# Delta rule's inverse in 32x32 blocks for two chunks at a time, in a hybrid encoder layer

**Profiler page.** The page is one execution under the profiler, slowest core; times in us unless marked ns, Lnnn a source line. Parts: engine busy times, 40 slices in busy tenths (PEclk is TensorE's granted clock), DMA queues, the critical chain, the costliest instruction groups (busy, mean ns, idle before and its releaser), DMA issues. The chain is left out here.

```text
span 2977.4 us, 97388 instructions; the slowest of 8 cores (2951.5 to 2977.4 us)
## 1 busy us (share of the span) xinstructions
PE 2648.9 (89%) x36478; PEld 1742.4 (59%) x36478; DVE 1651.0 (55%) x2651; ACT 1734.8 (58%) x4052; POOL 1097.9 (37%) x992
## 2 busy tenths in 40 slices
PE   3777789998999778999999999999999999967887
PEld 1344434443444356777777777777777777743443
DVE  2566457735777435555555555666666666742222
ACT  2555469933444256767777776777777777721111
POOL 4555645414000033423343333344444444413333
PEclk9888889999999889999999999999999999979998
DMA  5544222124111352423322323123323222246665
GB/s 184 147 114 114 47 95 71 45 80 156 64 66 65 112 97 36 79 41 50 73 49 44 67 50 44 36 53 54 53 56 57 51 51 51 40 130 213 196 211 173
DMA packets 386660, 254.23 MB, mean 85 GB/s; under 512 B 256256, under 2 KB 358288, under 8 KB 385952
## 3 DMA queue, kind: packets, MB, share of 16 engines
q1 hardware_dynamic: 372224, 194.94, 28.6%
q0 software_dynamic: 13984, 53.07, 5.2%
HBM read 172.18 MB, written 75.76 MB: 83 GB/s over the span
## 5 line engine op out<-in xcount | busy, mean ns | idle before, releaser
L1487 ACT ACTIVATE sb_pT<-ps 128x384 bf16<-128x384 f32 (+1 forms) x2816 | 1133.3, 488 | 433.3 <-PE ps L1457 426.7
L1457 PE MATMUL ps<-sb_qt,sb_kT 128*128 128x384 bf16 (+1 forms) x2816 | 908.4, 324 | 49.0 <-DMA sb_vp<-v_s 25.0
L1474 PE MATMUL ps<-sb_vp,sb_pT 128*128 128x129 bf16 x8192 | 924.4, 221 | 8.9 <-issue 8.9
L1474 PEld LDWEIGHTS ps<-sb_vp,sb_pT 128*128 128x128 bf16 x8192 | 697.6, 98 | 185.4 <-issue 17.8
L1403 POOL TENSOR_TENSOR sb_Sp<-sb_St,sb_EDC 128x512 f32<-128x512 f32 x126 | 140.1, 1112 | 696.2 <-DVE sb_St L1214 696.2
L1457 PEld LDWEIGHTS ps<-sb_qt,sb_kT 128*128 128x128 bf16 x2816 | 274.4, 97 | 121.6 <-issue 64.2
L699 PE MATMUL ps<-sb_hT,sb_wbf 128*128 128x512 bf16 x1024 | 238.9, 381 | 13.9 <-POOL sb_wbf L508 13.4
L1188 DVE COPY sb_W<-ps 128x768 f32<-128x768 f32 x256 | 242.8, 948 | 0.0
L1187 DVE TENSOR_TENSOR sb_NI<-ps,sb_msk 128x256 f32<-128x256 f32 x256 | 108.6, 424 | 241.4 <-PE ps L1076 240.9
L1072 PE MATMUL ps<-sb_W 64*64 64x64 f32 x5120 | 194.2, 222 | 14.2 <-issue 13.3
L648 PE MATMUL ps<-sb_hT,sb_wbf 128*128 128x512 bf16 x768 | 185.9, 386 | 8.2 <-PEq L420 4.7
(11 more groups left out here) (208 smaller groups left out, 4316.1 us busy)
## 6 DMA issues: line engine op xcount, KB each, us to landing
sb_xt<-x SPq DMA_DIRECT2D x64, 512.0 KB, 5.0
sb_BQ<-bT_s SPq DMA_DIRECT2D x128, 192.0 KB, 6.3
sb_wst<-w_in POOLq DMA_DIRECT2D x11, 2048.0 KB, 12.0
szT_s<-sb_fst SPq DMA_DIRECT2D x128, 128.0 KB, 1.8
sb_EG<-grow_s SPq DMA_DIRECT2D x128, 128.0 KB, 4.8
sb_sz<-szT_s SPq DMA_DIRECT2D x8, 2048.0 KB, 11.6
out<-sb_yt POOLq DMA_DIRECT2D x32, 512.0 KB, 6.2
bT_s<-sb_fst SPq DMA_DIRECT2D x96, 128.0 KB, 1.8
```

The lines of the kernel that those rows point to most:

```text
L1457: pe.matmul(ps[:, hh % 3, 0:w * 128], kT[:, g, n * 128:(n + 1) * 128], qt[b % 2][:, j * w * 128:(j + 1) * w * 128], start=True, stop=True) ...
L1474: i = pe.matmul(acc(j, a), pT[hh % NP][:, hs(a)], vp[:, kt, g, 0:129], start=(kt == 0 and a == 0), stop=(kt == NT - 1 and a == w - 1))
L1487: act.activation(out=pT[hh % NP][:, 0:w], in_=ps[:, hh % 3, 0:w], func=AF.Exp, scale=SCALE).then_inc(a_p, 1)
```

**Starting point.**

- median of 3 runs: 3001.24 us (2993.57 to 3175.86)
- span of the profiled execution, slowest core: 2977.4 us
- spans of the 8 cores: 2951.5 to 2977.4 us
- TensorE busy: 2648.9 us (89%)
- VectorE busy: 1651.0 us (55%)
- ScalarE busy: 1734.8 us (58%)
- GpSimd busy: 1097.9 us (37%)

**Computes.**

```python
k_beta = k * beta[..., None]
lower = jnp.where(strict, jnp.einsum('...id,...jd->...ij', k_beta, k) * decay, 0.0)
t_mat = lower + jnp.eye(CHUNK, dtype=lower.dtype)          # 64 x 64, unit lower triangular
rhs = jnp.concatenate([v * beta[..., None], k_beta * jnp.exp(g)[..., None]], axis=-1)
sol = lax.linalg.triangular_solve(t_mat, rhs, left_side=True, lower=True, unit_diagonal=True)
u, w = sol[..., :dv], sol[..., dv:]
...
def step(state, inp):
    v_new = uc - wc @ state
    o = qc @ state + ac @ v_new
    state = state * dc + kc.T @ v_new
```

**Patch.** The inverse is done for two chunks (cp = 0, 1) at once. Each 64x64 triangular matrix is split into 32x32 blocks; the two diagonal blocks of each head, direction and chunk are inverted as powers with one level less, four levels and a final product, in 32x32 tiles of TensorE (cp 0 in tiles (r, r), cp 1 in tiles (r, r^2)). Two merge products (m1, m2) then make the off-diagonal block. An inverse takes the units of two steps, four in each. The scan runs two steps behind instead of one, with nine units per step instead of eleven; the masked q-k product (IN) is kept as 64x64 blocks instead of in a zero-padded 128x128 matrix, so its product is eight matmuls instead of four; BQ has five buffers instead of three; w_out is staged one row block at a time instead of four. Costs in `delta_costs` are set anew. ScalarE's and GpSimd's operations of each chunk are the same, one step further ahead or behind.

```diff
-UNITS = (("n0", "z1"), ("l1",), ("z2",), ("l2",), ("z3",), ("l3",), ("z4",), ("l4",), ("kt",), ("l5", "kk"), ("l6", "z5"))
+INVERSE = (("n0", "l1", "l2", "l3"), ("l4", "l5", "m1", "m2"))
+UNITS = (("z1", "i0"), ("z2",), ("i1",), ("z3",), ("i2",), ("z4",), ("kt",), ("kk", "i3"), ("z5",))
...
+        A = [T("A%d" % i, [128, 2, 4, 64], F32) for i in range(2)]
+        W = [T("W%d" % i, [128, 2, 4, 3, 32], F32) for i in range(2)]
+        NI = [T("NI%d" % i, [128, 2, 4, 32], F32) for i in range(2)]
+        XS = T("XS", [128, 2, 384], F32)
+        PT = T("PT", [128, 2, 4, 32], F32)
+        Fbd = T("Fbd", [128, 2, 4, 128], BF16)
+        e32 = T("e32", [128, 64], F32)
+        IN = [T("IN%d" % i, [128, 4, 64], BF16) for i in range(5)]
...
+        XB = ps[:, 5:7, :]
+        XY = XB[:, :, 0:384].rearrange("p c (h k i) -> p c h k i", h=4, k=3)
+        XF = XB[:, :, 0:256].rearrange("p c (h i) -> p c h i", h=4)
+        XR = XB[:, :, 256:384].rearrange("p c (h i) -> p c h i", h=4)
+        XQ = XB[:, :, 384:512].rearrange("p c (h i) -> p c h i", h=4)
+        SF = XS[:, :, 0:256].rearrange("p c (h i) -> p c h i", h=4)
+        SR = XS[:, :, 256:384].rearrange("p c (h i) -> p c h i", h=4)
...
-        PAIRS = (((0, 0), (1, 2)), ((0, 1), (1, 3))), (((1, 0), (0, 2)), ((1, 1), (0, 3)))
-        byslot = lambda a: a.rearrange("p (i b) x -> p b i x", b=2)
-        slots = lambda a: a.rearrange("p (b i) x -> p b i x", b=2)
-        eye = msk[:, 0:1, :].to_broadcast([128, 4, 64])
+        quarter = lambda r: slice(32 * r, 32 * r + 32)
+        sub = lambda b: slice(32 * b, 32 * b + 32)
+        firsts = lambda cc: [(2 * p + way(cc, p), 1 - way(cc, p)) for p in range(2)]
+        eye = e32[:, 0:32].unsqueeze(1).unsqueeze(1).to_broadcast([128, 2, 4, 32])
...
+            def n0(n):
+                pe.wait_ge(v_a0, 2 * (n + 1))
+                if n >= 1:
+                    pe.wait_ge(v_f, 2 * n)
+                for h in range(4):
+                    for cp in range(2):
+                        for r in range(4):
+                            i = pe.matmul(XY[quarter(r), cp, h, 2], A[n % 2][quarter(r), cp, h, sub(r % 2)], e32[quarter(r), 0:32],
+                                          start=True, stop=True)
                 i.then_inc(p_n0, 1)
 
-            def level(s, k):
+            def level(n, k):
                 w, ni = W[(k - 1) % 2], NI[(k - 1) % 2]
                 if k == 1:
-                    pe.wait_ge(v_n0, 2 * (s + 1))
+                    pe.wait_ge(v_n0, 2 * (n + 1))
                 else:
-                    pe.wait_ge(v_l, 2 * (5 * s + k - 1))
-                for e in range(2):
-                    tiles = ((0, 0, e), (64, 0, 2 + e), (0, 64, 2 + e), (64, 64, e))
-                    if k <= 4:
-                        for r, o, h in tiles:
-                            rows, cols = slice(r, r + 64), slice(o, o + 64)
-                            pe.matmul(XY[cols, h, 0], w[rows, h, 2], w[rows, h, 0], start=True, stop=True)
-                    if k <= 5:
-                        for r, o, h in tiles:
-                            rows, cols = slice(r, r + 64), slice(o, o + 64)
-                            pe.matmul(XY[cols, h, 2], w[rows, h, 0], w[rows, h, 2], start=True, stop=True)
-                    for r, o, h in tiles:
-                        rows, cols = slice(r, r + 64), slice(o, o + 64)
-                        x = msk[rows, 0, :] if k == 1 else w[rows, h, 1]
-                        i = pe.matmul(XY[cols, h, 1], ni[rows, h], x, start=True, stop=True)
+                    pe.wait_ge(v_l, 10 * n + 2 * (k - 1))
+                for h in range(4):
+                    for kind in (0, 2, 1) if k <= 3 else (2, 1):
+                        for r in range(4):
+                            for cp in range(2):
+                                rows, to = quarter(r), quarter(r ^ 2 if cp else r)
+                                low = w[rows, cp, h, 2]
+                                up = A[n % 2][rows, cp, h, sub(r % 2)] if k == 1 else w[rows, cp, h, 0]
+                                x = e32[rows, 0:32] if k == 1 else w[rows, cp, h, 1]
+                                lhsT, rhs = {0: (low, up), 2: (up, low), 1: (ni[rows, cp, h], x)}[kind]
+                                i = pe.matmul(XY[to, cp, h, kind], lhsT, rhs, start=True, stop=True)
                 i.then_inc(p_l, 1)
+
+            def level5(n):
+                pe.wait_ge(v_l, 10 * n + 8)
+                first = [[r for r, s in firsts(2 * n + cp)] for cp in range(2)]
+                for h in range(4):
+                    for cp in range(2):
+                        for r in range(4):
+                            x, ni = W[0][quarter(r), cp, h, 1], NI[0][quarter(r), cp, h]
+                            pe.matmul(XF[quarter(r), cp, h, sub(r % 2)], ni, x, start=True, stop=True)
+                        for r in range(4):
+                            x, ni = W[0][quarter(r), cp, h, 1], NI[0][quarter(r), cp, h]
+                            if r in first[cp]:
+                                i = pe.matmul(XR[quarter(r), cp, h], x, ni, start=True, stop=True)
+                            else:
+                                i = pe.matmul(XF[quarter(r), cp, h, sub(1 - r % 2)], e32[quarter(r), 0:32], e32[quarter(r), 32:64],
+                                              start=True, stop=True)
+                i.then_inc(p_l, 1)
+
+            def merge1(n):
+                pe.wait_ge(v_l, 10 * n + 9)
+                for h in range(4):
+                    for cp in range(2):
+                        for first, s in firsts(2 * n + cp):
+                            second = first ^ 1
+                            i = pe.matmul(XQ[quarter(second), cp, h], A[n % 2][quarter(first), cp, h, sub(s)], SR[quarter(first), cp, h],
+                                          start=True, stop=True)
+                i.then_inc(p_l, 1)
+
+            def merge2(n):
+                pe.wait_ge(v_l, 10 * n + 10)
+                for h in range(4):
+                    for cp in range(2):
+                        for first, s in firsts(2 * n + cp):
+                            second = first ^ 1
+                            i = pe.matmul(XF[quarter(first), cp, h, sub(s)], PT[quarter(second), cp, h], SF[quarter(second), cp, h, sub(s)],
+                                          start=True, stop=True)
+                i.then_inc(p_l, 1)
+
+            def inverse(s, u):
+                n = s // 2
+                if s % 2 == 0:
+                    n0(n) if u == 0 else level(n, u)
+                else:
+                    (lambda n: level(n, 4), level5, merge1, merge2)[u](n)
 
             def z1(cc):
...
                 pe.wait_ge(v_z, cc + 1)
-                pe.wait_ge(v_f, 2 * (cc + 1))
+                pe.wait_ge(v_f, 2 * (cc // 2 + 1))
                 for h in range(4):
-                    i = pe.matmul(Z[:, h], Fbd[:, h], zt[:, h], start=True, stop=True)
+                    i = pe.matmul(Z[:, h], Fbd[:, cc % 2, h], zt[:, h], start=True, stop=True)
...
             def z5(cc):
-                if cc + 2 < NCH:
-                    pe.wait_ge(v_a0, cc + 3)
-                    pe.wait_ge(v_in, 2 * (cc + 3))
+                if cc + 4 < NCH:
+                    pe.wait_ge(v_a0, cc + 5)
+                    pe.wait_ge(v_in, cc + 5)
+                elif cc + 1 < NCH:
+                    pe.wait_ge(v_kt, cc + 2)
                 else:
                     pe.wait_ge(v_sb, 2 * (cc + 1))
                     pe.wait_ge(v_st, 2 * (cc + 1))
...
                     for h in range(4):
                         pe.matmul(Z[half(p), h], qg[cc % 2][:, h, half(p)], Sb[cc % 2][:, way(cc, p), h], start=(h == 0), stop=False)
                 for h in range(4):
-                    i = pe.matmul(Z[:, h], Ibd[cc % 3][:, h], vn[:, h], start=False, stop=(h == 3))
+                    for p in range(2):
+                        i = pe.matmul(Z[half(p), h], IN[cc % 5][half(p), h], vn[half(p), h], start=False, stop=(h == 3))
                 i.then_inc(p_z5, 1)
...
             pe.wait_ge(a_one, 2)
-            kt(0)
-            yield
             kk(0)
             yield
-            for s in range(NCH + 2):
-                inv, scan, nxt = s < NCH, 1 <= s <= NCH, s + 1 < NCH
+            kk(1)
+            yield
+            for s in range(NCH + 3):
+                inv, scan = s < NCH, 2 <= s < NCH + 2
+                if scan:
+                    z1(s - 2)
                 if inv:
-                    n0(s)
+                    inverse(s, 0)
+                yield
                 if scan:
-                    z1(s - 1)
+                    z2(s - 2)
                 yield
-                for k, other in ((1, z2), (2, z3), (3, z4)):
+                for u, other in ((1, z3), (2, z4)):
                     if inv:
-                        level(s, k)
+                        inverse(s, u)
                     yield
                     if scan:
-                        other(s - 1)
```

(271 more changed lines are left out.)

8 lines of the change are left out of this document (4 added, 4 removed).

**Outcome.** Run time went up by 18.3%.

The changed kernel is slower: 3555.68 us median of 5 runs (3540.23 to 3690.25) against 3023.08 us for the kernel before on the same chips; ratio 1.1827, 95% interval 1.1724 to 1.1931. In some executions of any of these kernels the cores of a die show a lower clock and the time is some per cent longer; medians in this document are of all executions, ratios of the others alone. The profiled execution has a span of 3549.3 us on its slowest core (3488.9 to 3549.3 us over the eight), against 2977.4 us before.

What follows compares the result with a forecast made beforehand. TensorE was taken as the bound: the inverse falls from 5.06 to 4.2 us per chunk, 0.85 us less, and fewer units save about 0.3 us more, 74 us over 64 chunks; predicted 2930 us, range 2850 to 3090.

Steps and rivals of the forecast that it cites:

- TensorE is the bound: Where the change acts, TensorE limits the time: busy 972.17 us of a 1000 us stretch, ScalarE 751.14, VectorE 631.26.
- its sum: TensorE's time for the inverse of two chunks: 6.3 + 0.86 + 8 x 0.16 = 8.4 us, 4.2 us per chunk.
- entries: Entry and exit of a level of the inverse on TensorE: 0.16 us each, eight counted for two chunks.
- The count: The changed inverse needs 480 products, 960 TensorE instructions, for two chunks.
- TensorE's own gain: Inverse 0.85 us less per chunk, two units fewer per step about 0.3 us more: 74 us over 64 chunks.
- The time per instruction: In the inverse, 14.5 ns today, 28 ns with two tiles busy, read as streaming; 7 ns taken after the change.
- The 64 instructions of the merges: Products joining the inverse's blocks for two chunks: 13 ns per instruction, entered as 0.86 us.
- The strongest way to slower: If 14.5 ns is the least between instructions, inverse 7.6 us per chunk, kernel about 3150 us; slower by over 2% 0.23.
- VectorE's saving lies off the path: VectorE's copies of the inverse's blocks fall by some 3 us per chunk, without shortening the kernel.

**Why the prediction was wrong.**

**The main cause.** The changed kernel is 18% slower because TensorE runs out of instructions, and after most of the long stops its clock is at 1.2 GHz for a time. The float32 inverse went from 256 to 480 matmul instructions per chunk, each with a weight load, and a level of two chunks is 384 instructions of the queue in under 2 us. Instructions arrive in transfers of 16384 bytes, 256 at a time. All 126 stops over 1.5 us between 1100 and 3150 us lie at one place modulo 256 instructions, and each ends 1.2 to 2.0 us after such a transfer has ended. In the account of the main stage (1588.0 us before, 2168.8 us after, +580.8 us) gaps grew by 396.8 us. Time at 1.2 GHz grew from 29.7 to 497.7 us, half of which is lost: 234.0 us. TensorE's work, in time at 2.4 GHz, fell by 50.1 us. With the inverse's operands in bfloat16 instead of float32, which is one instruction per product instead of two, and all else as in the changed kernel, the time was 2990.07 us, 0.9945 of before. With each of those bfloat16 products issued twice it was 3567.82 us, 1.1768 of before. The kernel before with its products cut in two halves of 32 columns, and no other change, showed the same stops, 62 over 1.5 us in 1950 us of the main stage instead of 14 in 1500 us.

The Trainium skill, "Advanced Engine Details and Errata", section "ISA Cache", gives a line of the instruction cache as 16 KB, 256 instructions; the trace agrees, with one 16384-byte transfer per 256 instructions. It also says "Only 2 cache lines!", next to 128 KB for TensorE. The trace fits two lines: no transfer for a block started before TensorE had entered the block ahead of it.

**That TensorE is the bound**, which the prediction took for both kernels, held before the change: busy 972 of 1000 us. It did not hold after: in the same 1000 us of the span it was busy for 802 us at a clock of 0.87, and the time beyond that was mostly a wait called "issue", 130.1 us on the level's line alone. The step of the prediction that failed is its sum: it took TensorE's time as the number of instructions times the time of each, plus entries, with no term for supplying them. In its place the runs showed 396.8 us more in gaps and 234.0 us lost at 1.2 GHz.

**The count** of 960 instructions for two chunks was right, and TensorE's own gain had the right sign and about two thirds of its size: 74 us forecast, 50 us measured. The gain was not lost in a wrong estimate of small products. It was outweighed.

**The time per instruction** was read from two cases, 14.5 ns with four tiles in flight and 28 ns with two, and put down to streaming. That reading was wrong. Cutting 64 columns to 32 in the 64x64 tiles of the kernel before left 15 ns with four in flight. In 32x32 tiles of the kernel after it was 8.3 ns with four in flight (the transposition n0: 64 in 0.69 us, less 0.16 us of entry) and 8.3 ns with eight (the levels), in float32 and bfloat16 alike, where 7 ns had been taken. So going from four tiles to eight brought nothing; what sets the 8.3 ns was not tested. The 64 instructions of the merges, two tiles in flight, started 16.2 ns apart, where 13 ns had been taken (and 64 x 13 ns is 0.83 us, not the 0.86 us of the sum). The Trainium skill, "TensorEngine Tiling (Array Packing)", section "Instruction Overhead", says that a free dimension of 1 takes as long as one of 60; the 15 ns at 32 as at 64 columns agree with that.

**The strongest way to slower** had the right side and the wrong mechanism. It asked whether 14.5 ns was the least time between instructions, which would have given 3150 us. Instructions followed each other faster than that, and the danger was in being fast: at 8.3 ns a pair, 128 pairs take 1.1 us. Every block run through in under 3 us was followed by a stop, 2.9 us on average after the shortest ones.

**That VectorE's saving lies off the path** held: over the whole kernel VectorE's busy time fell from 1651.0 to 1404.1 us, 3.9 us per chunk where about 3 had been forecast, and the kernel got slower.

**What could be read before the change.** The page of the kernel before shows the instruction transfers (307 packets, 5.03 MB, so 16.4 KB each):

```profile
q8 instruction: 307, 5.03, 0.8%
```

The waits called "issue" were there in small: 33 of 244 boundaries with 52 us of stops. The old kernel's blocks of 256 took 3.8 us or more. The change put up to 384 instructions into less than 2 us, which is 256 in about 1.1 us.

Left open: whether the same 960 instructions, spread evenly between attention's products, would be supplied in time. It wasn't tried. Nor was the clock held up apart from the stops. That 93 of the 97 stretches at 1.2 GHz begin in the next ten products of scores after a stop over 1.5 us ties them together, but is no experiment. Nor is it shown what makes a transfer start late. In the kernel before, the other transfers took 9% of the DMA engines' time in the 2 us after the entry into a block where the next instruction transfer began within 1 us, and 65% where it began after 4 to 6 us; in the kernel after it was 5% and 29%.

**What to carry to other kernels.**

Count TensorE's queue instructions, weight loads included, per microsecond of the densest stretch, and compare with the time that a block of 256 took where the trace shows no stop. Here blocks of under 3 us were followed by a stop every time; between 3 and 7 us some were, and over 7 us 7 of 230 in the five kernels. Then look when the transfer for the next block starts and ends. Smaller tiles multiply instructions (and float32 doubles them), so packing the array pays only while the supply keeps up. When idle time is called "issue" in the middle of a loop without waits, number the instructions and look for a fixed distance between the stops.

**What was not expected of the hardware.**

- A stop of instruction supply costs twice: 2.8 us on average for one over 1.5 us, and often a stretch at 1.2 GHz behind it (after the stop that ended at 2022.28 us, from 2022.65 to past 2027.56 us, where a product of scores still took 0.52 us). Over the main stage 470 us of gaps came with 498 us at half clock.
- In the kernel after, instructions for TensorE were fetched one block of 256 ahead and no further: each transfer started 0.15 to 8.1 us after the entry into the block ahead, and no block was entered earlier than 1.2 us after its end.
- In 32x32 tiles float32 instructions and bfloat16 ones follow each other at the same pace (8.3 ns apart), though one product in float32 takes two of them. In the 64x64 tiles the pace is 15 ns at 64 and at 32 columns.
- Even with TensorE's work down by 155 us, in the run with bfloat16 operands, the main stage took 1597.6 us against 1588.0: 124 us more in gaps and 40 us more lost at 1.2 GHz took all of it back.
